# Moving work between the steps of an attention loop on one core: projection tiles, a table switch, a weight wait and a conversion

## The chip, the core and the metric

The kernel runs on one core of a Trainium2 chip. The core has five engines that run side by side and meet only at semaphores: TensorE (PE in the rows, matrix products; PEld is its loading of weights), VectorE (DVE), ScalarE (ACT), GpSimd (POOL) and SyncE (SP, which here only starts transfers). All of them work on one SBUF; TensorE writes its products into eight PSUM banks of 512 fp32 columns, and DVE and ACT read them from there. The metric is the time of one execution on the device in microseconds.

## What is computed

A sequence of 1024 tokens with 1024 features goes through two blocks of two layers each. The change touches only the second block, whose layer is, cut to what matters:

```python
h = rms_norm_2(h_res, norm_gain[li])
f_in, q, k, v, gate = jnp.split(h @ w_in[li], splits, axis=-1)
f_out = fourier_mixer(f_in, w_fourier[li])
q = apply_partial_rotary(rms_norm_2(q, q_norm_gain[li]), cos, sin)   # 4 heads, 2 components of 64
k = apply_partial_rotary(rms_norm_2(k, k_norm_gain[li]), cos, sin)
s = einsum('bqhcd,bkhcd->bhcqk', q, k) * scale
p = softmax(s)
o = einsum('bhqk,bkhd->bqhd', p[:, :, 0] - lam * p[:, :, 1], v)
a_out = rms_norm_2(o, subln_gain[li]) * (1.0 - lambda_init)
y = jnp.concatenate([f_out, a_out], axis=-1) * silu(gate)
h_res = h_res + y @ w_out[li]
```

Sixteen meta tokens stand ahead of the 1024, so the length is T2 = 1040. Everything is fp32 in accuracy: each product is made of three passes over operands that are split into a high part (fp32r) and the rest (high by high, high by low, low by high).

## The kernel before

**The attention loop.** In each of the two layers of the second block, four heads run one after the other. A head has nine query blocks (eight of 128 queries, the ninth of 16), and each block is one step, so a layer has 36 steps, `t = 9 * h + i`, and two more at the end. In a step TensorE makes the scores of one query block against all 1040 keys for both components: six score tiles of 346 or 348 keys, `scores2(t, 0)` to `scores2(t, 5)` (two matmuls each, L1373 and L1374), which rotate through three PSUM banks. A score tile can start only when DVE has emptied the one three before it. DVE empties each (`evacuate`, L2426: negated copy into SBUF with the row minimum), ACT takes the exponential with its sum (L1946), DVE combines the two components (`combine`, three instructions, L2434 to L2436), TensorE turns the result (`transposes2`, L1387), ACT copies the turned tiles out (L1912, L1914), and after three steps TensorE multiplies with the values (`values2`, L1396). The combine and the transposes belong to the step before: in step t, TensorE turns t - 1.

**Projection items.** The products that make q, k, v and the gate of the coming head are cut into thirds of the 1040 columns, called items: `k0 k1 k2`, `q0`, `v0`, `g0` and so on, 24 matmuls each (`third`, L1309), into two further PSUM banks that ACT empties. The table `STEPS2` says for each head and step which items TensorE makes: the first string of a pair goes between score tiles 2 and 3, the second goes after the transposes, or, where there is a second string, between two groups of the transposes (`turn_groups`). `k`, `q` and `w` belong to the next head, `v`, `g` and `vt` (the transposes of v) to this one. `y0` to `y5` in the last head are the first products with the output weights: `y0` and `y1` are the two halves of the first block of 16 rows. In step 0 of heads 1 to 3, the first item is made ahead of the waits for this head's keys and queries.

**The queries of the next head.** ACT makes the high part of the queries in two pieces (`high_queries(h, 0)` for the first 1024, `high_queries(h, 1)` for the last 16, L1892), DVE the low part (`low_queries`, L2417), and SP moves the high part across partitions (`stack_queries`, L600). DVE does `low_queries(h, 1)` in step 0 of head h, after the combine of the step before and before the first evacuate of the new head.

**The gate.** `gate_silu(h)` (L1871) loads the table that holds silu, applies it to 128x1040 values, and loads the exp and ln table again (L1872). For heads 1 and 2 it stands at the end of step 0 of the next head.

**The output product.** When the last gate item is made, POOL splits the eight tiles of the output weights into H (one CAST at L677 and four TENSOR_TENSOR at L680 per tile), and counts each finished tile in the semaphore `w_split`. The gated rows are converted block by block: `high_mixed(n)` on ACT (L1901, L1902), `low_mixed(n)` on DVE (L2458, L2459), then `product(n, dh)` on TensorE (L1331). Blocks 0 to 2 (`EARLY2 = 3`) are made as items `y0` to `y5`; block 3 is made by two calls in the two steps after the last head, block 4 and the rest after the loop.

## Time and profile before

| | us |
|---|---|
| median of three runs | 3544.5 |
| lowest and highest run | 3538.84 and 3548.97 |
| the profiled execution (it is the lowest of the three) | 3538.84 |
| its span in the trace | 3537.0 |
| TensorE busy | 3351.6 (95%) |
| VectorE busy | 2059.3 (58%) |
| ScalarE busy | 1568.5 (44%) |
| GpSimd busy | 1456.2 (41%) |

The page shows TensorE busy in nearly every slice of the span at a granted clock of 0.984 of full speed on average. A line number with the operation says which of the pieces above a row belongs to. The four heads of the first layer of this block run from 2354 us to 2757 us of the span; those of the second layer lie 692.97 us later, in the same pattern.

### The profile page before, as it was taken

What the parts mean: (1) busy time and instruction counts of PE and PEld (TensorE: products, weight loads), DVE (VectorE), ACT (ScalarE), POOL (GpSimd) and SP (SyncE); (2) the same over time, 40 slices, a digit from 0 to 9 for tenths busy, and PEclk for the clock granted to TensorE, in tenths of its full rate; (3) what the DMA queues carried; (4) which work ended last, traced back from release to release, by engine and by line L of the source; (5) the groups of instructions that cost most, each with busy time, mean ns of one, the idle gap of its engine ahead of it and who ended that gap; (6) DMA issues with size and microseconds to landing.
All of it is one profiled execution on the core that took longest, in us unless ns stands there. A gap on an engine that the chain in (4) does not pass through costs nothing.

```text
span 3537.0 us, 59949 instructions
## 1 busy us (share of the span) xinstructions
PE 3351.6 (95%) x18080; PEld 2723.0 (77%) x18080; DVE 2059.3 (58%) x5230; ACT 1568.5 (44%) x3221; POOL 1456.2 (41%) x1830
## 2 busy tenths in 40 slices
PE   8999999999999999999999999989998999899988
PEld 6888887666777888887666779977886799778866
DVE  5766665767256766665767254257665332576653
ACT  5545443444245545443444243145554331456542
POOL 6555564332624555564332621123344221333352
PEclk9999999999999999999999999999999999999999
DMA  5111112111321111112111322211112521111124
GB/s 151 37 31 36 30 36 58 45 37 31 101 90 51 37 31 36 30 36 57 46 37 31 101 90 72 67 45 28 46 53 65 162 76 60 41 40 32 53 82 147
DMA packets 217951, 206.47 MB, mean 58 GB/s; under 512 B 17949, under 2 KB 185261, under 8 KB 216669
## 3 DMA queue, kind: packets, MB, share of 16 engines
q1 hardware_dynamic: 197536, 137.80, 13.9%
q0 software_dynamic: 12208, 47.03, 3.8%
q10 hardware_dynamic: 7920, 18.19, 1.6%
q8 instruction: 136, 2.23, 0.3%
q14 instruction: 151, 1.23, 0.1%
HBM read 148.04 MB, written 37.01 MB: 52 GB/s over the span
## 4 chain that ended last, share of the span: by engine, by line
PE 71%; DVE 11%; issue 7%; ACT 4%; POOL 2%; DMA 2%; DVEq 1%; ACTq 0%; SPq 0%; POOLq 0%
PE banks L1024 24%; PE banks L1309 7%; PE banks L1193 5%; PE banks L1245 5%; PE banks L1217 4%; PE banks L1331 4%; PE banks L1396 3%; PE banks L1139 2%; PE banks L1149 2%; PE banks L1272 2%; PE banks L1161 2%; PE banks L1387 2%; PE banks L1062 1%; DVE BB L2112 1%; DVE SM L2264 1%
## 5 line engine op out<-in xcount | busy, mean ns | idle before, releaser
L1024 PE MATMUL banks<-H,whi 128*128 128x512 f32 x3200 | 1044.7, 408 | 4.9 <-ACT VT L1536 3.9
L1024 PEld LDWEIGHTS banks<-H,whi 128*128 128x128 f32 x3200 | 572.2, 188 | 183.8 <-issue 65.6
L1024 PE MATMUL banks<-H,wlo 128*128 128x512 f32 x1600 | 631.2, 395 | 0.0
L677 POOL CAST whi<-raw 128x1024 fp32r<-128x1024 f32 x150 | 165.0, 1100 | 924.4 <-PE banks L1024 383.1
L680 POOL TENSOR_TENSOR wlo<-raw,whi 128x256 fp32r<-128x256 f32 (+1 forms) x246 | 402.1, 1651 | 12.1
L1309 PE MATMUL banks<-H,whi 128*128 128x346 f32 (+1 forms) x1536 | 381.0, 331 | 10.0 <-DVEq L431 8.1
L1024 PEld LDWEIGHTS banks<-H,wlo 128*128 128x128 f32 x1600 | 301.3, 188 | 69.1
L2426 DVE TENSOR_SCALAR_CACHE_REDUCE SP<-banks 128x346 f32<-128x346 f32 (+3 forms) x432 | 201.1, 513 | 220.4 <-PE banks L1374 219.6
L1309 PEld LDWEIGHTS banks<-H,whi 128*128 128x128 f32 x1536 | 272.1, 193 | 17.2 <-issue 14.0
L1678 ACT ACTIVATE SM<-SM,stt 128x256 f32<-128x256 f32 (+1 forms) x256 | 124.7, 488 | 320.9 <-DVE stt L2269 320.9
L1309 PE MATMUL banks<-H,wlo 128*128 128x346 f32 (+1 forms) x768 | 250.7, 326 | 0.0
L2135 DVE TENSOR_TENSOR EX<-EX,QB 128x128 f32<-128x128 f32 (+1 forms) x448 | 242.2, 564 | 2.2 <-issue 0.3
L2248 DVE TENSOR_TENSOR SM<-banks,cst 128x512 f32<-128x512 f32 (+1 forms) x128 | 84.2, 657 | 187.2 <-PE banks L1139 187.2
L1245 PE MATMUL banks<-H,whi 128*128 128x346 f32 (+3 forms) x768 | 183.6, 324 | 3.2 <-DVE H L2065 2.0
L1373 PE MATMUL banks<-KM,QH 128*128 128x346 f32 (+3 forms) x432 | 160.4, 374 | 24.7 <-DMA QH<-QH 19.3
L1193 PE MATMUL banks<-H,CHI 128*128 128x512 f32 x512 | 164.6, 403 | 8.2 <-DVE CLO L2280 8.2
L1946 ACT ACTIVATE SP<-SP,st 128x1040 f32<-128x1040 f32 x144 | 166.3, 1158 | 12.9 <-DVE st L2489 12.5
L1217 PE MATMUL banks<-H,CHI 128*128 128x512 f32 x512 | 162.3, 398 | 1.5 <-DVE CLO L2280 1.5
L2145 DVE COPY AT<-banks 32x32 f32<-32x32 f32 (+1 forms) x384 | 76.4, 199 | 146.9 <-PE banks L1069 122.5
L680 POOL TENSOR_TENSOR H<-raw,H 128x256 fp32r<-128x256 f32 (+2 forms) x128 | 148.1, 1172 | 19.7 <-POOL H L677 18.1
L2135 DVE TENSOR_TENSOR EX<-EX,KB 128x128 f32<-128x128 f32 (+1 forms) x448 | 153.5, 369 | 2.0
L1309 PEld LDWEIGHTS banks<-H,wlo 128*128 128x128 f32 x768 | 148.0, 193 | 0.0
(311 smaller groups left out, 7291.0 us busy)
## 6 DMA issues: line engine op xcount, KB each, us to landing
raw<-in_w_in SPq DMA_DIRECT2D x148, 512.0 KB, 3.9
raw<-in_w_out SPq DMA_DIRECT2D x64, 256.0 KB, 2.6
XT<-x_resident POOLq DMA_DIRECT2D x18, 512.0 KB, 4.1
x_resident<-XT POOLq DMA_DIRECT2D x18, 512.0 KB, 2.9
raw<-in_w_out SPq DMA_DIRECT2D x18, 512.0 KB, 4.6
RQ<-QR SPq DMA_DIRECT2D x112, 64.0 KB, 2.0
XB<-x_resident POOLq DMA_DIRECT2D x14, 512.0 KB, 4.6
SR<-cat_resident SPq DMA_DIRECT2D x16, 448.0 KB, 3.6
```

The costliest lines, as they stand in the source:

```text
L677: link(nc.gpsimd.tensor_copy(hi, src))
L680: last = nc.gpsimd.tensor_tensor(lo[:, a:a + n], src[:, a:a + n], hi[:, a:a + n].bitcast(F32), ALU.subtract)
L1024: last = nc.tensor.matmul(bank(half if bk is None else bk), w[:, slot, k, :], H[:, part, a:a + 512], start=k == 0 and n == 0, stop=k == DT ...
L1193: last = nc.tensor.matmul(bank(s), c[:, t % 2, s, :], H[:, part, t * 512:t * 512 + 512], start=t == 0 and n == 0, stop=t == CT - 1 and n == 2)
L1217: last = nc.tensor.matmul(bank(s), c[:, th, t % 8, :], H[:, part, t * 512:t * 512 + 512], start=t == 0 and n == 0, stop=t == CT - 1 and n ...
L1245: last = nc.tensor.matmul(psum[item % 2][:, 0:n], w[:, slot, k, :], H[:, part, k * T2 + a:k * T2 + a + n], start=k == 0 and m == 0, stop=k ...
L1309: last = nc.tensor.matmul(bk[:, 0:n], w[:, slot, k, :], H[:, part, k * T2 + a:k * T2 + a + n], start=k == 0 and m == 0, stop=k == DT - 1 a ...
L1331: last = nc.tensor.matmul(bk[0:m, :], c[:, n % 2, t, 0:m], H[:, part, b:b + 512], start=t == 0 and i == 0, stop=t == CT2 - 1 and i == 2)
L1373: nc.tensor.matmul(bk, QH[:, c, q0:q0 + nq], KM[:, h % 2, c, a:a + n], start=True, stop=False)
L1946: last = nc.scalar.activation(SP[0:nq, t % 2, c, :], SP[0:nq, t % 2, c, :], ACT.Exp, scale=-1.0, bias=st[:, 8 + c:9 + c], accum_out=st[:, ...
L2135: return V.tensor_tensor(e, e, x, ALU.mult)
L2426: V.tensor_scalar(SP[0:nq, t % 2, c, a:a + n], psum[2 + k % 3][0:nq, 0:n], -1.0, None, ALU.mult, ALU.min, accum_out=st2[0:nq, t % 2, 3 * c ...
```

## The change

The table `STEPS2` moves items from step 0 of heads 1, 2 and 3: `k0` (head 1) and `v2` (head 2) go from between the score tiles of step 0 to those of step 1; `k0` of head 2, which stood there in step 1, goes between the groups of transposes; `v2` of head 3 stays in step 0 but goes behind score tile 5. TensorE makes all items of the first string ahead of the head's waits, which now is one item in each case. On ACT, `high_queries(h, 1)` goes from the end of a head to the start of the next, and `gate_silu` of heads 1 and 2 from the end of step 0 of the next head to the end of the head's own step 8. `weights_to` is gone: `mixed(n)` waits once for all eight tiles of output weights. `high_mixed(3)` and `low_mixed(3)` go from step 8 of the last head to step 36, behind the copies of the turned tiles on ACT and behind the combine on DVE. POOL drops its wait for the stacked queries ahead of the loads of the first three residual blocks, and SP starts the load of output weight tile 1 ahead of the last head's second `stack_queries`.

```diff
--- before.py
+++ after.py
@@ -188,9 +188,9 @@
 LOG_EXP = "natural_log_exp_and_others"
 PRO2 = "k0 k1 k2 q0 sk q1 q2 v0 sq v1 v2 vt g0 g1 g2"
 STEPS2 = [[("k0", ""), ("k1", ""), ("k2", ""), ("sk", "q0"), ("q1", "q2"), ("sq", ""), ("w0", ""), ("", ""), ("w1", "")],
-          [("v2 k0", ""), ("", ""), ("vt k1", "k2"), ("sk", "q0"), ("q1", "q2"), ("sq", "g0"), ("g1", ""), ("g2", ""), ("w0", "")],
-          [("v1 v2", ""), ("k0", ""), ("vt k1", "k2"), ("sk", "q0"), ("q1", "q2"), ("sq", "g0"), ("g1", ""), ("g2", ""), ("w0", "")],
-          [("v1 v2", ""), ("vt g0", "g1"), ("g2", ""), ("", ""), ("", ""), ("", ""), ("", "y0 y1"), ("", "y2 y3"), ("", "y4 y5")]]
+          [("v2", ""), ("k0", ""), ("vt k1", "k2"), ("sk", "q0"), ("q1", "q2"), ("sq", "g0"), ("g1", ""), ("g2", ""), ("w0", "")],
+          [("v1", ""), ("v2", "k0"), ("vt k1", "k2"), ("sk", "q0"), ("q1", "q2"), ("sq", "g0"), ("g1", ""), ("g2", ""), ("w0", "")],
+          [("v1", "v2"), ("vt g0", "g1"), ("g2", ""), ("", ""), ("", ""), ("", ""), ("", "y0 y1"), ("", "y2 y3"), ("", "y4 y5")]]
 EARLY2 = 3
 X_SLOT = (2, 0, 1, 2, 0, 1, 0, 1, 0)
 X_NTH = [X_SLOT[:_n].count(X_SLOT[_n]) for _n in range(9)]
@@ -636,8 +636,8 @@
                     stack_queries(h + 1, 0)
                     if 0 < h < HEADS2 - 2:
                         tile_in(n + 3)
+                out_in(1)
                 stack_queries(HEADS2 - 1, 1)
-                out_in(1)
                 store_head(HEADS2 - 2)
                 out_in(2)
                 out_in(3)
@@ -930,7 +930,6 @@
                     apart(pool)
 
                 pool.wait_ge(g("rp_ready"), L * 2 * HEADS2 + 2 * HEADS2)
-                pool.wait_ge(g("qd2_in"), (L + 1) * HEADS2 * 32)
                 apart(pool)
                 for n in range(EARLY2):
                     come(n)
@@ -1310,11 +1309,9 @@
                                                     start=k == 0 and m == 0, stop=k == DT - 1 and m == 2)
                     return last
 
-                def weights_to(t):
-                    pe.wait_ge(g("w_split"), DEPTH * W_A + L * W_B + W_B - CT2 + t + 1 + 2)
-
                 def mixed(n):
 
+                    pe.wait_ge(g("w_split"), DEPTH * W_A + L * W_B + W_B + 2)
                     pe.wait_ge(g("bcl_ready"), L * (ST + 1) + n + 1)
 
                 def product(n, dh, bk, tiles=range(CT2)):
@@ -1324,8 +1321,6 @@
                     if tiles[0] == 0:
                         mixed(n)
                     for t in tiles:
-                        if (n, dh) == (0, 0):
-                            weights_to(t)
                         b = t * D + dh * 512
                         for i, (c, part) in enumerate(((hi, 0), (hi, 1), (lo, 0))):
                             last = nc.tensor.matmul(bk[0:m, :], c[:, n % 2, t, 0:m], H[:, part, b:b + 512],
@@ -1403,8 +1398,9 @@
                     first, second = step_items2(t)
                     lump = lump2_of(t)
                     if i == 0 and 0 < h < HEADS2:
-                        item(*first[0])
-                        first = first[1:]
+                        for it in first:
+                            item(*it)
+                        first = []
                     if i == 0 and h < HEADS2:
                         pe.wait_ge(g("kd2_in"), (L * HEADS2 + h + 1) * 32)
                         pe.wait_ge(g("qd2_in"), (L * HEADS2 + h + 1) * 32)
@@ -1927,6 +1923,8 @@
                     first, second = step_items2(t)
                     lump = lump2_of(t)
                     nxt = h < HEADS2 - 1
+                    if i == 0 and 0 < h < HEADS2:
+                        high_queries(h, 1)
                     for it in first:
                         take(*it)
                     if lump:
@@ -1948,9 +1946,6 @@
                     if (h, i) == (HEADS2 - 1, 7):
                         act.wait_ge(g("proj_ready"), i0 + ITEM2[("y", h, 1)] + 1)
                         high_mixed(2)
-                    if (h, i) == (HEADS2 - 1, 8):
-                        act.wait_ge(g("s_ready"), (L * NS2 + NS2) * 6)
-                        high_mixed(EARLY2)
                     for it in second:
                         take(*it)
                     if rows_last:
@@ -1961,15 +1956,14 @@
                         high_keys(h + 1)
                     if i == 7 and nxt:
                         high_queries(h + 1, 0)
-                    if i == 8 and nxt:
-                        high_queries(h + 1, 1)
-                    if ("g", h, 2) in first + second and not nxt:
+                    if ("g", h, 2) in first + second and not nxt or i == 8 and h and nxt:
                         gate_silu(h)
-                    if i == 0 and 1 < h < HEADS2:
-                        gate_silu(h - 1)
                     if (h, i) == (HEADS2 - 1, 5):
                         high_mixed(0)
                         high_mixed(1)
+                    if t == NS2:
+                        act.wait_ge(g("s_ready"), (L * NS2 + NS2) * 6)
+                        high_mixed(EARLY2)
                 act.wait_ge(g("gate_ready"), L * GATES + GATES)
                 act.wait_ge(g("w_split"), DEPTH * W_A + L * W_B + W_B + 2)
 
@@ -2503,8 +2497,7 @@
                         output(h - 1, 2)
                     if i in (5, 8):
                         output(h, (i - 5) // 3)
-                    if (h, i) == (HEADS2 - 1, 8):
-                        low_mixed(EARLY2)
+                low_mixed(EARLY2)
                 low_mixed(EARLY2 + 1)
                 output(HEADS2 - 1, 2)
 
```

TensorE at the start of head 2 (step 0), before: the last score tile of the first three, and what follows. L1373 and L1374 are the two matmuls of a score tile, L1309 is a projection item.

```order
L1369 ISA
L1373 MATMUL banks<-KM,QH 128x346
L1374 MATMUL banks<-KM,QL 128x346
L1339 ISA
L1305 ISA
L1309 MATMUL banks<-H,whi 128x346 x2
L1309 MATMUL banks<-H,wlo 128x346
```

And now, where the same three kinds of instruction are L1368, L1369 and L1308:

```order
L1364 ISA
L1368 MATMUL banks<-KM,QH 128x346
L1369 MATMUL banks<-KM,QL 128x346
L1364 ISA
L1368 MATMUL banks<-KM,QH 128x346
L1369 MATMUL banks<-KM,QL 128x346
```

The item has left this place: score tile 3 stands right behind score tile 2.

ACT at the end of head 1 and the start of head 2, before: the exponentials of the 16 queries of step 8, then the last queries (QH), two items of v, and the copies of the turned tiles.

```order
L1946 ACTIVATE SP,st<-SP,st 16x1040 x2
L1886 ISA
L1888 ISA
L1892 CAST QH<-QN 64x16 x2
L1752 ISA
L1753 ACTIVATE VT<-banks 128x346
L1752 ISA
L1753 ACTIVATE VT<-banks 128x346
```

Now:

```order
L1944 ACTIVATE SP,st<-SP,st 16x1040 x2
L1866 ISA
L1867 ACT_TABLE_LOAD
L1867 ACTIVATE GB<-GB 128x1040
L1868 ACT_TABLE_LOAD
L1882 ISA
L1884 ISA
L1888 CAST QH<-QN 64x16 x2
L1748 ISA
L1749 ACTIVATE VT<-banks 128x346
```

Two table loads and the silu stand between the exponentials and the last queries. The same holds at the start of head 3; at the start of head 1 nothing stands between them.

ACT at the end of the last head, now: the copies of the turned tiles of the last step, then the conversion of block 3 (BHI<-SR and BHI<-GB), which stood ahead of the four copies and of two evacuations of y items before.

```order
L1905 ISA
L1908 COPY A2T<-banks 128x4x16
L1965 ISA
L1895 ISA
L1896 ISA
L1897 CAST BHI<-SR 128x896
L1898 CAST BHI<-GB 128x128
```

The conversion is the last thing that ACT does in step 36.

## Rows read from the trace of the kernel before

**Rows 1.** The page: the span, busy time and instructions of each engine.

```profile
span 3537.0 us, 59949 instructions
PE 3351.6 (95%) x18080; PEld 2723.0 (77%) x18080; DVE 2059.3 (58%) x5230; ACT 1568.5 (44%) x3221; POOL 1456.2 (41%) x1830
```

**Rows 2.** Timeline of TensorE, head 1, item, score tile 3: start us, us, operation.

```profile
2443.71 0.48 PE L1309 MATMUL banks<-H,whi 128*128 128x348 f32 x2
...
2447.53 0.32 PE L1373 MATMUL banks<-KM,QH 128*128 128x346 f32 x1
```

**Rows 3.** Timeline of DVE at the same place.

```profile
2443.25 2.08 DVE L2436 SCALAR_TENSOR_TENSOR SP<-SP,st 16x1040 f32<-16x1040 f32 x1
2445.26 1.40 DVE L2417 TENSOR_TENSOR QL<-QN,QH 64x16 fp32r<-64x16 f32 x2
2446.68 0.52 DVE L2426 TENSOR_SCALAR_CACHE_REDUCE SP<-banks 128x348 f32<-128x348 f32 x1
```

**Rows 4.** Timeline of ACT, head 2: last exponential, last queries, table switch.

```profile
2538.13 1.15 ACT L1946 ACTIVATE SP<-SP,st 16x1040 f32<-16x1040 f32 x1
2539.28 0.40 ACT L1892 CAST QH<-QN 64x16 fp32r<-64x16 f32 x2
...
2549.40 1.28 ACT L1871 ACT_TABLE_LOAD   x1
...
2551.78 1.28 ACT L1872 ACT_TABLE_LOAD   x1
```

**Rows 5.** Timeline of DVE, head 2: the last low queries and the first evacuations.

```profile
2541.66 0.34 DVE L2417 TENSOR_TENSOR QL<-QN,QH 64x16 fp32r<-64x16 f32 x2
2542.03 0.52 DVE L2426 TENSOR_SCALAR_CACHE_REDUCE SP<-banks 128x348 f32<-128x348 f32 x1
2542.48 0.52 DVE L2426 TENSOR_SCALAR_CACHE_REDUCE SP<-banks 128x348 f32<-128x348 f32 x1
```

**Rows 6.** Timeline of TensorE, head 2: score tile 3 of step 0; transposes of v.

```profile
2544.75 0.32 PE L1373 MATMUL banks<-KM,QH 128*128 128x346 f32 x1
...
2561.28 0.65 PE L1347 MATMUL banks<-cst,VT 128*128 128x128 f32 x4 [1.55 <-ACT rso L1753]
...
2562.71 0.59 PE L1309 MATMUL banks<-H,whi 128*128 128x346 f32 x2 [0.21 <-ACT VK L1753]
```

**Rows 7.** Timeline of TensorE, head 3: score tile 3 of step 0; transposes of v.

```profile
2647.24 0.32 PE L1373 MATMUL banks<-KM,QH 128*128 128x346 f32 x1
...
2656.29 0.27 PE L1347 MATMUL banks<-cst,VT 128*16 128x128 f32 x1 [0.94 <-ACT VK L1753]
```

**Rows 8.** Timeline of POOL: the first and the last of eight splits.

```profile
2672.48 1.04 POOL L677 CAST H<-raw 128x1024 fp32r<-128x1024 f32 x1 [28.92 <-PE banks L1309]
...
2706.10 4.16 POOL L680 TENSOR_TENSOR H<-raw,H 128x256 fp32r<-128x256 f32 x4
```

**Rows 9.** Timeline of TensorE: first and eighth weight tile of y0.

```profile
2705.20 0.63 PE L1331 MATMUL banks<-H,whi 128*16 128x512 f32 x2 [0.91 <-DVE wlo L2459]
...
2710.31 0.64 PE L1331 MATMUL banks<-H,whi 128*16 128x512 f32 x2
```

**Rows 10.** Timeline of ACT, DVE and TensorE at the last head's end.

```profile
2744.27 0.92 ACT L1901 CAST BHI<-SR 128x896 fp32r<-128x896 f32 x1
...
2754.07 0.47 ACT L1912 COPY A2T<-banks 128x64 f32<-128x64 f32 x2 [0.53 <-PE banks L1387]
...
2746.43 0.29 DVE L2459 TENSOR_TENSOR BLO<-GB,BHI 128x128 fp32r<-128x128 f32 x1
...
2754.23 0.73 PE L1331 MATMUL banks<-H,BHI 128*128 128x512 f32 x2
```

**Rows 11.** Stretches: busy of each engine, granted clock, DMA share, GB/s.

```profile
2420.00:2424.00 4.00, 3.95 (x17) 3.78 (x18) 2.56 (x12) 2.66 (x6) 3.62 (x6) 0.58 0.00 0
2562.00:2566.00 4.00, 3.56 (x14) 3.38 (x15) 1.17 (x1) 0.80 (x3) 0.00 (x0) 0.66 0.00 0
2638.00:2640.00 2.00, 2.00 (x17) 1.93 (x15) 1.97 (x6) 1.72 (x4) 0.00 (x0) 1.00 0.96 244
```

## The prediction, made before the changed kernel ran

> **What bounds the kernel now.** I read the page first: TensorE is busy 95% of the span, every other engine under 60% [rows 1]. So a microsecond costs time if it is put between two pieces of TensorE work, unless TensorE waits shortly behind it and the wait shrinks by as much. Then I read TensorE's timeline through the four heads of one layer and looked only at the idle times in brackets. Through heads 1 and 2 they are few and short but for one wait ahead of the transposes of v [rows 6], and in step 1 of each of these heads there is none. The second layer repeats the first with the same times, so each term below counts twice.
>
> **Step 0 of a head, the main part of the change.** At the start of a head DVE does the combine of the last step, then the low part of the last 16 queries, then empties the first score tile. Score tile 3 needs the bank of tile 0. In head 1 the item `k0` runs on TensorE from 2443.71 to 2447.53, 3.82 us [rows 2]. DVE begins to empty tile 0 at 2446.68 and takes a new tile every 0.45 us, the distance of the two evacuations at 2542.03 and 2542.48 [rows 3, 5]. So the bank is free at 2447.13. The item today fills a time in which TensorE can do nothing else for the scores, and it ends only 0.4 us after the bank is free.
>
> Without the item, TensorE waits from 2443.71 to 2447.13, 3.4 us, and tiles 4 and 5 then come at DVE's pace, another 0.3 (an estimate: two tiles at 0.45 instead of about 0.3). The item is not gone: it is made in step 1, where TensorE has no gap. **Head 1 loses 3.7 us** per layer.
>
> In heads 2 and 3 a second thing comes in. `gate_silu` now stands between the last exponentials and `high_queries(h, 1)`, and DVE waits for those queries before it empties anything. Its length is the distance from the start of the first table load to the end of the second: 2551.78 + 1.28 - 2549.40 = 3.66 us [rows 4]. The queries then start at 2539.28 + 3.66 = 2542.94 and end at 2543.34. DVE needs 0.37 for its low part, so the first evacuation begins at 2543.71 instead of 2542.03, and the bank is free at 2544.16 [rows 4, 5]. TensorE has been idle since 2544.75 - 3.82 = 2540.93 [rows 6]. That is 3.2 us, with 0.3 for DVE's pace 3.5. In head 3 the same instructions stand 102.5 us later (2647.24 against 2544.75 [rows 7, 6]), so the same 3.5 us.
>
> Something comes back in both. In head 2 the transposes of v wait 1.55 us for ACT, which still has the exponentials and rso ahead, and 0.21 follow before the next item [rows 6]. With `k0` behind the first transposes, ACT finishes the exponentials and rso while TensorE makes that item, so these 1.8 us go: **head 2 loses 1.7**. In head 3 the wait of 0.94 us ahead of the last transpose of v [rows 7] is there because ACT runs the table switch just before; moved, it goes: **head 3 loses 2.6** (3.5 - 0.9). The three heads cost 8.0 us per layer.
>
> On the table switch the two sources differ. The rows show the first load starting right at the end of the exponentials and no gap behind the first load, 1.28 us each. The Trainium skill (ScalarE: Activation LUTs, What ACT_TABLE_LOAD costs) adds a drain to each load, about 2.66 us per switch. By that, the queries of heads 2 and 3 would come 2.8 us later still, and four heads in all would add 11 us to the sum. The measured 3.66 us for both loads and the silu decides.
>
> **The wait for the output weights.** Today the product `y0` takes each weight tile as it comes. TensorE starts at 2705.20 and begins the eighth tile at 2710.31 [rows 9], right after POOL ends its last split at 2706.10 + 4.16 = 2710.26 [rows 8]. POOL's eight splits begin when the last gate item is done (2672.48) and take 37.8 us in a row, and nothing in the change makes them shorter or starts them earlier against TensorE. With a single wait for all eight tiles, `y0` starts at 2710.3: **5.1 us** lost per layer. All of `y0` and `y1` then follow, and the transposes behind them need nothing from the time won. `y0` cannot be overtaken, since everything behind it is queued on TensorE in order.
>
> **Block 3 of the gated rows.** TensorE starts `product(3, 0)` at 2754.23. Its operand was converted ten microseconds before (ACT from 2744.27, DVE done at 2746.72, a chain of 2.45 us). Now ACT does its part after the last copy, which ends at 2754.07 + 0.47 = 2754.54, so DVE is done at 2756.99 [rows 10]. **2.8 us** lost per layer. What follows (values, the other half, the later blocks) hangs on TensorE.
>
> **POOL's and SP's early transfers.** POOL now issues its three loads about when its last projection split ends, without waiting for the stacked queries, and SP the 512 KB weight tile right behind the stacked queries. In 2638 to 2640 us the 16 DMA engines are already 0.96 busy with the queries [rows 11], so the queries of head 3 land later. I cost it at nothing: they may land up to about 3 us later, since the scores of step 0 then wait for DVE anyway. If that cover is gone it costs up to 3 us per layer. The Trainium skill (DMA: Bandwidth & Descriptors, Issuing engines are not separate DMA queues) says that transfers of several engines interleave on the same 16 DMA engines; by it the transfers share rather than queue, and the sum stays.
>
> **TensorE's clock.** After a wait the granted clock falls to 1.2 GHz for some microseconds. The stretch 2420 to 2424, behind two waits, has a mean of 0.58, so 4 x 0.42 = 1.7 us are lost; 2562 to 2566, behind the wait for ACT in head 2, has 0.66, so 1.4 us [rows 11]. The change adds five waits per layer. The bounds for each are 0 and 1.7 (a wait of 1.55 in head 2 had a price, 0.94 in head 3 had none that I can see). I take 1.7 for the longest (5.1 us) and 1.25 for the other four, since the first 0.9 us behind a wait in step 0 go at DVE's pace at either clock. The drop in head 2 goes with its wait, -1.4. Together 1.7 + 4 x 1.25 - 1.4 = 5.3 per layer.
>
> **Sum.** Per layer 8.0 + 5.1 + 2.8 = 15.9, with the clock 21.2; twice, 42.4. On the profiled execution of 3538.84 us this gives **3581 us**. That execution is the lowest of three and 5.7 us under their median of 3544.5, so the run taken may well lie a few us above. About 0.3% (11 us) is what a measurement of this kernel can tell from no change.
>
> **The rivals.**
> 1. *The clock stays up.* TensorE's granted clock doesn't fall behind the new waits, or falls while DVE sets the pace. For it: I saw no price behind the wait of 0.94 us. Against it: 1.55 us cost 1.4. It gives 3538.8 + 2 x (15.9 - 1.4) = 3568, and if the heads give back more behind them, down to 3558. Chance 0.18.
> 2. *The queries of head 3 or the table switch come later than their rows,* as transfers collide at 0.96 share, or DVE slows: in head 1 its last low queries take 1.40 us where head 2 has 0.34 [rows 3, 5]. Three to six us more at two heads of each layer give 3593 to 3605. Chance 0.10.
> 3. *ACT and DVE set the pace, TensorE only follows.* The items in step 0 would then be filler, step 1 would have room for them, and the waits at `y0` and block 3 would be made up before the next exchange with DVE. For it: the score loop does wait on DVE, and the relief on ACT (1.8 + 0.9 us, and 1.4 of clock) is real. Then nothing is added and 2 x 4.1 = 8.2 us go: 3531, not slower than before. It decides if TensorE has over 3.7 us of idle time in step 1 of each head; the timeline shows none, and 95% busy speaks against it. Chance 0.03 for faster, 0.04 for within 0.3%.
> 4. *The edits don't do what they say.* The order of instructions shows that they do; no chance of its own.
>
> **How the numbers follow.** The forecast has 0.65, rival 1 0.18, rival 2 0.10, rival 3 0.07. The range from 3562 to 3597 holds the forecast with the clock between nothing and 1.7 for each wait and small errors of the head terms, most of rival 1 and the lower part of rival 2, and leaves out about 0.2. Slower by over 0.3%: 0.93; within 0.3%: 0.04; faster: 0.03.
>
> **What would show it.** In the timeline of TensorE after: score tile 3 of step 0 with an idle time of 3.2 to 3.4 us ahead of it, released by DVE's evacuation, at heads 1, 2 and 3; a wait of about 6 us (5.1 + 0.9) ahead of `y0`, put down to POOL; 2.8 us ahead of `product(3, 0)`, put down to DVE; no wait of 1.55 us at the transposes of v of head 2. In the windows behind these waits, a granted clock of 0.5 to 0.7. It would be wrong if the stretch from the start of head 1 to `y0` were not longer by about 8 us than before, or if the waits were there and the span grew by much less than their sum.

## The result and the profile after

| | before | after |
|---|---|---|
| median of the runs compared, us | 3546.7 (4 runs) | 3599.7 (4 runs) |
| lowest and highest, us | 3538.84 and 3550.31 | 3597.12 and 3603.02 |
| the profiled execution, us | 3538.84 | 3603.49 |
| mean granted clock of TensorE | 0.984 | 0.974 |

The ratio is 1.0153, with a 95% interval from 1.0137 to 1.0169. The changed kernel is slower by 53 us by the medians, 54 by the ratio. The prediction said slower, by 42 us to 3581; the time lies just above its range, which ended at 3597.

The page of the changed kernel, its span and busy times, to be held against [rows 1]:

```profile
span 3601.6 us, 59973 instructions
PE 3382.7 (94%) x18080; PEld 2745.5 (76%) x18080; DVE 2055.1 (57%) x5230; ACT 1568.3 (44%) x3221; POOL 1454.6 (40%) x1830
```

DVE, ACT and POOL did the same work as before. TensorE made the same 18080 matmuls, yet was busy 31.1 us longer. That is not more work but the same at a lower clock, and it is already half of the 64.6 us by which the two spans of the profiles differ. The other half must be idle time. The waits of TensorE in the changed kernel, grouped (total us, times, longest us), show where:

```profile
PE banks L1368 <- DMA QH<-QH: 27.4, 4, 9.7
PE banks L1368 <- DVE SP L2420: 17.6, 8, 3.4
PE banks L1326 <- POOL H L680: 12.3, 2, 6.2
PE banks L1326 <- DVE BLO L2453: 6.4, 4, 2.8
```

The same view of the kernel before has fewer of them:

```profile
PE banks L1373 <- DMA QH<-QH: 19.3, 2, 9.7
PE banks L1373 <- DVE SP L2426: 5.2, 6, 1.8
PE banks L1331 <- DVE wlo L2459: 1.8, 2, 0.9
```

Since everything comes twice (two layers), two waits for POOL's splits are new and two for a DMA at the queries, the waits for DVE at the score tiles have grown from 5.2 to 17.6 us, and those for block 3 (BLO) now stand among the large ones. In the order of time, in the first layer (TensorE's timeline: start us, us, operation, idle time before it and its releaser):

```profile
2446.28 0.66 PE L1368 MATMUL banks<-KM,QH 128*128 128x346 f32 x1 [3.37 <-DVE SP L2420]
...
2551.26 0.43 PE L1368 MATMUL banks<-KM,QH 128*128 128x346 f32 x1 [3.39 <-DVE SP L2420]
...
2573.91 0.27 PE L1342 MATMUL banks<-cst,VT 128*16 128x128 f32 x1 [0.33 <-ACT VK L1749]
...
2656.95 0.42 PE L1368 MATMUL banks<-KM,QH 128*128 128x348 f32 x1 [4.19 <-DMA QH<-QH]
...
2727.09 1.03 PE L1326 MATMUL banks<-H,whi 128*16 128x512 f32 x2 [6.18 <-POOL H L680]
...
2781.46 1.22 PE L1326 MATMUL banks<-H,BHI 128*128 128x512 f32 x2 [2.83 <-DVE BLO L2453]
```

These are the five waits of the forecast, in their places: score tile 3 in heads 1 and 2, the start of head 3, `y0`, and `product(3, 0)`. The wait of 1.55 us at the transposes of v of head 2 [rows 6] has gone, and 0.33 is left. Only the fourth row differs from what was expected. Head 3 waits 4.19 us for a DMA, at its first score tile (348 keys), and not 3.2 for DVE at tile 3.

The 0.66 us of the first row already tell of the clock: at full clock, a matmul of 346 keys takes 0.32 in a row [rows 2] and 0.43 as the first behind a wait (below). The stretches behind the five waits (us from and to; busy of PE, PEld, DVE, ACT, POOL; granted clock, DMA share, GB/s):

```profile
2446.00:2450.00 4.00, 3.73 (x17) 3.31 (x18) 2.84 (x13) 0.90 (x4) 0.99 (x2) 0.54 0.40 118
2450.00:2454.00 4.00, 4.00 (x14) 3.39 (x13) 3.40 (x9) 2.09 (x4) 0.00 (x0) 0.61 0.05 13
2551.00:2555.00 4.00, 3.74 (x18) 3.05 (x19) 2.65 (x13) 1.19 (x4) 0.00 (x0) 0.64 0.02 2
2555.00:2559.00 4.00, 4.00 (x12) 3.30 (x11) 3.68 (x9) 1.80 (x4) 0.00 (x0) 0.51 0.00 0
2657.00:2659.00 2.00, 2.00 (x9) 1.73 (x10) 1.41 (x6) 0.00 (x0) 0.00 (x0) 0.73 0.05 4
2659.00:2661.00 2.00, 2.00 (x11) 1.59 (x10) 1.73 (x7) 0.33 (x2) 0.00 (x0) 0.50 0.00 0
2661.00:2663.00 2.00, 2.00 (x8) 2.00 (x9) 0.01 (x1) 1.98 (x4) 0.00 (x0) 0.50 0.00 0
2663.00:2665.00 2.00, 2.00 (x9) 2.00 (x8) 0.00 (x0) 0.47 (x2) 0.00 (x0) 0.56 0.00 0
2727.00:2731.00 4.00, 3.91 (x10) 1.37 (x11) 2.68 (x7) 2.40 (x4) 0.00 (x0) 0.50 0.30 83
2731.00:2735.00 4.00, 4.00 (x15) 1.49 (x14) 1.02 (x1) 0.00 (x0) 0.00 (x0) 0.75 0.13 38
2781.00:2785.00 4.00, 3.54 (x8) 2.82 (x9) 0.41 (x2) 0.00 (x0) 0.58 (x2) 0.50 0.82 271
2785.00:2789.00 4.00, 4.00 (x13) 3.13 (x12) 0.00 (x0) 0.00 (x0) 0.00 (x0) 0.67 0.35 106
```

At 0.50 TensorE runs at 1.2 GHz, the lower of its two levels. A stretch of 4 us at 0.54 loses 4 x 0.46 = 1.8 us. Added up behind each wait: 3.4 in head 1, 3.4 in head 2, 3.4 in head 3, 3.0 at `y0`, 3.3 at block 3 (3.1 without the 0.46 us that still belong to the wait), in all 16.3 us in this layer. [Rows 11] had been read as 1.4 and 1.7 for one wait.

Two more things stand in the stretches. In head 1 the clock falls once more, behind a wait of 1.57 us at the transposes of v that the kernel before has too (1.58 us), where it costs nothing. First the kernel before, then the changed one:

```profile
2462.00:2466.00 4.00, 4.00 (x27) 4.00 (x27) 0.22 (x1) 0.13 (x1) 0.00 (x0) 1.00 0.00 0
2466.00:2470.00 4.00, 4.00 (x28) 3.93 (x28) 3.31 (x9) 3.22 (x6) 0.00 (x0) 1.00 0.00 0
```

```profile
2466.00:2470.00 4.00, 3.57 (x15) 3.07 (x14) 1.62 (x2) 1.34 (x4) 0.00 (x0) 0.60 0.00 0
```

And in the second layer the waits at `y0` (6.12 us) and at block 3 (2.83 us) are as long as in the first, but only about half as much clock is lost behind them, 1.5 and 1.7 us:

```profile
3457.00:3461.00 4.00, 3.73 (x11) 1.36 (x12) 3.05 (x5) 2.14 (x4) 0.14 (x1) 0.62 0.36 95
3461.00:3465.00 4.00, 4.00 (x19) 1.62 (x17) 0.53 (x1) 0.59 (x1) 0.00 (x0) 1.00 0.09 26
3508.00:3512.00 4.00, 1.74 (x6) 1.46 (x7) 1.29 (x2) 0.88 (x2) 1.78 (x3) 0.91 0.38 140
3512.00:3516.00 4.00, 4.00 (x13) 3.15 (x13) 0.00 (x0) 0.00 (x0) 0.00 (x0) 0.67 0.80 237
```

**Where the time went.** TensorE's timeline can be cut at the starts of the groups of `values2`, which stand at the same place of the program in every kernel. Where nothing in it changed, such a stretch repeats within 0.25 us from kernel to kernel, most of them within 0.05. The one of `y0` does not: it draws 34.3 to 36.5 us. The stretches of the first layer, summed by part, us:

| part | before | after | longer by |
|---|---|---|---|
| head 1, from `values2` in step 7 of the head before to `values2` in its step 4 | 58.64 | 66.38 | 7.7 |
| head 2, the same | 68.38 | 71.74 | 3.4 |
| head 3, the same | 65.65 | 72.36 | 6.7 |
| `y0`, `y1` | 34.52 | 42.05 | 7.5 |
| the last head's end and block 3 | 41.01 | 46.62 | 5.6 |

That is 31.0 us in the first layer, and 28.3 in the second; the first is a dear draw, since with POOL's wait or SP's order put back (below) the stretches of `y0` and block 3 read 40.5 to 40.7 and 45.4 to 45.6 us in both layers, though neither edit changes the order of work there. All other stretches are equal, but for the one between the two layers: it draws 318 to 328 us in any kernel, also in two that differ nowhere near it, and it took 6.3 us more in this profile of after than in that of before. So the two profiled executions are 64.6 us apart where the medians are 53 apart.

### The profile page after: what moved, and what is told of

It is laid out like the page before. It is cut to its first block, busy times and chain, and to the rows that moved or that the text cites. A ratio compares the mean times of both kernels' runs of the same rounds, so it can differ in the third digit from the quotient of the medians.

```text
span 3601.6 us, 59973 instructions
## 1 busy us (share of the span) xinstructions
PE 3382.7 (94%) x18080; PEld 2745.5 (76%) x18080; DVE 2055.1 (57%) x5230; ACT 1568.3 (44%) x3221; POOL 1454.6 (40%) x1830
## 4 chain that ended last, share of the span: by engine, by line
PE 72%; DVE 11%; issue 7%; ACT 4%; DMA 2%; POOL 2%; DVEq 1%; ACTq 0%; SPq 0%; POOLq 0%
PE banks L1023 24%; PE banks L1308 7%; PE banks L1192 5%; PE banks L1244 5%; PE banks L1326 4%; PE banks L1216 4%; PE banks L1391 3%; PE banks L1138 2%; PE banks L1271 2%; PE banks L1148 2%; PE banks L1061 2%; PE banks L1160 2%; PE banks L1382 1%; DVE BB L2106 1%; PE banks L1368 1%
## 5 line engine op out<-in xcount | busy, mean ns | idle before, releaser
L1308 PE MATMUL banks<-H,whi 128*128 128x346 f32 (+1 forms) x1536 | 385.1, 334 | 9.9 <-DVEq L431 8.1
L1308 PEld LDWEIGHTS banks<-H,whi 128*128 128x128 f32 x1536 | 275.1, 195 | 17.4 <-issue 14.0
L1308 PE MATMUL banks<-H,wlo 128*128 128x346 f32 (+1 forms) x768 | 252.2, 328 | 0.0
L1368 PE MATMUL banks<-KM,QH 128*128 128x346 f32 (+3 forms) x432 | 166.0, 386 | 45.3 <-DMA QH<-QH 27.4
L1308 PEld LDWEIGHTS banks<-H,wlo 128*128 128x128 f32 x768 | 149.3, 194 | 0.0
```

The lines of the kernel that those rows point to most:

```text
L1308: last = nc.tensor.matmul(bk[:, 0:n], w[:, slot, k, :], H[:, part, k * T2 + a:k * T2 + a + n], start=k == 0 and m == 0, stop=k == DT - 1 a ...
L1368: nc.tensor.matmul(bk, QH[:, c, q0:q0 + nq], KM[:, h % 2, c, a:a + n], start=True, stop=False)
```

## The experiments

The theory: the five waits are sized as forecast and the excess is the clock behind them. The rival: the excess is the transfers that were started early, and the way in which they push the queries of head 3.

**TensorE kept busy during the waits.** Matmuls on constants into a bank that is free fill the five waits: 5 behind score tile 2 in heads 1 and 2, 6 ahead of head 3's waits, 9 ahead of `y0` and 4 ahead of `product(3, 0)`. Nothing else is changed.

```diff
+                def idle_work(bk, count):
+                    for _ in range(count):
+                        nc.tensor.matmul(bk[:, 0:384], cc(C_ONES), cst[:, 0:384], start=True, stop=True)
...
+                        if h == HEADS2 - 1:
+                            pe.wait_ge(g("proj_free"), i0 + free + 1)
+                            idle_work(psum[free % 2], 6)
...
+                    if i == 0 and 0 < h < HEADS2 - 1:
+                        pe.wait_ge(g("proj_free"), i0 + free + 1)
+                        idle_work(psum[free % 2], 5)
...
+                            idle_work(bk, 9)
...
+                        idle_work(psum[0], 4)
```

> The changed kernel with TensorE kept at work during its five new waits of each layer: 5 or 6 fp32 matmuls of 384 columns on constants, into a free bank, where score tile 3 (heads 1 and 2) or the queries (head 3) are awaited, 9 ahead of y0, 4 ahead of product(3, 0). They are about as long as the waits, so no wait is shortened; only the clock behind it can change. Theory (each new wait costs about 3 us more in lowered clock, as the windows behind them show 0.50 to 0.75 over 8 us): about 26 us faster than the changed kernel, 3574. Rival (the clock costs 1.25 to 1.7 per wait, as the prediction took it, and the missing 12 us lie elsewhere): 8 to 11 us faster, 3590.

Measured 3575.6 us, ratio 1.0088 [1.0075, 1.0102], 24 us faster than the changed kernel with 58 matmuls more (each has two records, so that the five of head 1 read x10). Its mean clock is 0.987. TensorE's timeline in head 1, and in a second fence the stretches behind it:

```profile
2447.83 3.39 PE L1398 MATMUL banks<-cst 128*128 128x384 f32 x10
2451.37 0.43 PE L1370 MATMUL banks<-KM,QH 128*128 128x346 f32 x1 [0.15 <-DVE SP L2434]
```

```profile
2452.00:2456.00 4.00, 3.94 (x25) 3.29 (x25) 3.08 (x15) 2.64 (x6) 0.09 (x1) 1.00 0.44 131
2456.00:2460.00 4.00, 4.00 (x21) 3.50 (x21) 2.29 (x3) 0.35 (x2) 0.00 (x0) 1.00 0.00 0
```

The score tile comes just as late (3.39 + 0.15 us instead of 3.37), but at a clock of 1.00. Against the kernel before, the five parts now lose 3.8, 0.6, 3.9, 5.0 and 2.9 us: 16.1 in the first layer instead of 31.0. The clock is therefore 14.9 us in the first layer (12.7 in the second, by the same table). By part it is 3.9, 2.7, 2.9, 2.6 and 2.7 us, in the second layer 4.0, 2.7, 3.1, 1.2 and 1.6. The matmuls cannot save anything but clock, so this part is shown and not only argued. It is near the 16.3 us summed from the stretches, but not the same thing: in heads 2 and 3 some 0.6 us of the 3.4 do not show in the time, and head 1 holds the further lowered stretch at 2466 us, which here stands at 1.00. At `y0` the split into work and clock is uncertain by about 2 us, which is what this stretch draws by itself.

**One part of the change undone at a time.** The table of the items and TensorE's `first` list, as before:

```diff
-                        for it in first:
-                            item(*it)
-                        first = []
+                        item(*first[0])
+                        first = first[1:]
```

> The changed kernel with the old table of items (and the old rule that only the first item of a string is made ahead of the head's waits); everything else as changed. Theory (a filler taken out of step 0 costs its whole length plus the clock): head 1 gives back 7.7 us, head 2 about 3.4, head 3 about 1 since its wait for the queries' transfer stays: 24 us faster over two layers, 3576. Rival (the clock is cheap): 13 us, 3587. Rival (ACT and DVE pace the heads): nothing, 3600.

Measured 3576.5, 1.0087 [1.0071, 1.0102]: the table is worth 23 us, the largest part.

The single wait for the weights:

```diff
-                    pe.wait_ge(g("w_split"), DEPTH * W_A + L * W_B + W_B + 2)
...
+                        if (n, dh) == (0, 0):
+                            weights_to(t)
```

> The changed kernel with the wait for the output weights per tile again. Theory: 5.1 us of wait and 2.1 to 2.5 of clock per layer go, 14 to 15 us, 3585. Rival (clock cheap): 10 to 12. Rival (made up before the next exchange): nothing.

Measured 3587.0, 1.0123 [1.0108, 1.0139]: 13 us.

The conversion of block 3, back in step 8 on both engines:

```diff
+                    if (h, i) == (HEADS2 - 1, 8):
+                        act.wait_ge(g("s_ready"), (L * NS2 + NS2) * 6)
+                        high_mixed(EARLY2)
...
+                    if (h, i) == (HEADS2 - 1, 8):
+                        low_mixed(EARLY2)
```

> The changed kernel with the conversion of block 3 in step 8 of the last head again. Theory: 2.8 us of wait and 2.8 of clock per layer, 11 us faster, 3589. Rival (clock cheap): 8 us or less.

Measured 3594.9, 1.0138 [1.0123, 1.0154]: 5 us, where 11 were expected. The stretch itself does what was expected: it is 40.99 us long, as before the change, where the changed kernel takes 46.62 (and 41.18 for 45.42 in the second layer), so 9.9 us less in both. The difference from the medians is within what the stretch between the layers draws from run to run. I go by the stretches, and what the part is worth in a median stays open between 5 and 10 us.

ACT's order, undone: the last queries at the end of a head and `gate_silu` of heads 1 and 2 in the next head.

```diff
-                    if i == 0 and 0 < h < HEADS2:
-                        high_queries(h, 1)
...
-                    if ("g", h, 2) in first + second and not nxt or i == 8 and h and nxt:
+                    if i == 8 and nxt:
+                        high_queries(h + 1, 1)
+                    if ("g", h, 2) in first + second and not nxt:
                         gate_silu(h)
+                    if i == 0 and 1 < h < HEADS2:
+                        gate_silu(h - 1)
```

> The changed kernel with ACT's old order at the start of a head (the last 16 queries at the end of a head, the table switch with the gate at the end of step 0 of the next). Theory: in head 2 DVE is released 1.8 us earlier, so the wait ahead of score tile 3 falls from 3.4 to about 1.6 and the clock behind it stays up (the wait of 2.79 us in another run left it at 1.00); in head 3 the wait for the queries' transfer stays, and 0.6 us at the transposes of v come back: about 3 us per layer, 3593. Rival (the switch hides behind the combine anyway): no change, 3600.

Measured 3595.2, 1.0137 [1.0118, 1.0155]: some 4 us. The wait in head 2 is less than half as long (TensorE's timeline):

```profile
2553.87 0.43 PE L1368 MATMUL banks<-KM,QH 128*128 128x346 f32 x1 [1.56 <-DVE SP L2422]
```

The stretches behind it:

```profile
2556.00:2558.00 2.00, 2.00 (x10) 1.97 (x10) 1.30 (x7) 1.82 (x5) 0.00 (x0) 0.63 0.00 0
2558.00:2560.00 2.00, 2.00 (x6) 1.42 (x6) 1.49 (x5) 1.98 (x3) 0.00 (x0) 0.52 0.00 0
```

So 1.8 us of the wait is the table switch ahead of the queries, and 1.56 stays from the item that has left. This shorter wait costs 2 x 0.37 + 2 x 0.48 = 1.7 us of clock, half of the price of one of 3.4. That the clock would stay up behind it, as was expected, was wrong.

**The table alone, in the kernel before.** The first diff of this group reversed, on the kernel before.

> The kernel before with the new table of items alone (and all items of a first string ahead of the head's waits). Theory: head 1 loses its 7.7 us (wait of 3.4 and clock), heads 2 and 3 have waits of about 1.6 us since no table switch stands ahead of the queries, and win 1.9 back at the transposes of v in head 2: 9 to 10 us per layer, 3564 to 3566. Rival (all three heads lose the same as in the changed kernel): 14 to 17 us per layer, 3575 to 3580.

Measured 3567.5, 1.0065 [1.0049, 1.008], with waits of 3.38 us in head 1 and 1.52 and 1.56 in heads 2 and 3, a little over the 3564 to 3566 expected. The heads are 11.1 us longer per layer, and `y0` another 1.9 by the dearer of its draws. By the medians both directions agree: 21 and 23 us.

**The early transfers.** Four runs. POOL's wait for the stacked queries put back into the changed kernel:

```diff
+                pool.wait_ge(g("qd2_in"), (L + 1) * HEADS2 * 32)
```

> The changed kernel with POOL's wait for the stacked queries ahead of its three loads again; SP's early weight tile stays. Theory (POOL's 1.06 MB share the DMA engines with the queries of head 3, so these land late, but behind that wait DVE's late release stands): the wait of 4.2 us ahead of head 3's scores goes or shrinks below 1, a wait of about 3 us ahead of score tile 3 comes instead, and 2 to 5 us are won over two layers: 3596. Rival (the transfer is all that holds head 3): 14 us, 3586.

Measured 3597.4, 1.0147 [1.0131, 1.0163], so next to nothing: head 3 waits 3.40 us for DVE in place of 4.19 for the DMA. SP's order put back:

```diff
-                out_in(1)
                 stack_queries(HEADS2 - 1, 1)
+                out_in(1)
```

> The changed kernel with SP's weight tile behind the second stacking of queries again; POOL's early loads stay. Theory: the wait for the queries of head 3 shrinks by 1 to 2 us (0.5 of some 2.4 MB less on the DMA engines), the time by 0 to 3 us: 3598. Rival (the weight tile is what delays the queries): the wait of 4.2 us goes.

Measured 3590.7, 1.0135 [1.0118, 1.0153]. This was a miss: 9 us won where 2 were expected. TensorE's timeline at the start of head 3:

```profile
2655.98 0.42 PE L1368 MATMUL banks<-KM,QH 128*128 128x348 f32 x1 [2.79 <-DMA QH<-QH]
...
2657.54 0.42 PE L1368 MATMUL banks<-KM,QH 128*128 128x346 f32 x1 [0.34 <-DVE SP L2420]
```

The stretches there, in the same kernel:

```profile
2656.00:2660.00 4.00, 3.66 (x21) 2.80 (x21) 3.22 (x15) 1.45 (x7) 0.00 (x0) 1.00 0.29 74
2660.00:2664.00 4.00, 4.00 (x28) 3.75 (x27) 0.00 (x0) 2.77 (x6) 0.00 (x0) 1.00 0.15 59
```

The one wait of 4.19 us has become two, of 2.79 and 0.34, with three score tiles between them, and the granted clock stays at 1.00 behind both. The wait is shorter by 1 us only; the other 2.5 us per layer are the clock that never fell. This is the profiled execution, 3586.9 us. Another took 3587.1, and two took 3594.4 and 3596.1 at a lower mean clock (0.976 instead of 0.978), so whether the clock stays up behind these waits each time is not shown. Both transfers undone:

> The changed kernel with both early transfers undone (POOL waits for the stacked queries, SP's weight tile behind the second stacking). Theory: the queries of head 3 land in time, but DVE's late release then makes one wait of 3.4 us ahead of score tile 3, behind which the clock falls; so it is no better than POOL's wait alone, 3595 to 3598, and worse than SP's order alone (3591), where two waits of 2.8 and 0.3 us left the clock up. Rival (the transfers cost what the wait of 4.2 us and its clock amount to): 3586.

Measured 3600.3, 1.0157 [1.0142, 1.0173], no better than the changed kernel and a little over the 3595 to 3598 expected. The queries land earlier, and DVE's late release makes one wait of 3.39 us out of it, so that head 3 takes nearly as long as in the changed kernel (71.9 us for 72.4). And POOL's early loads alone, in the kernel before (the added line above taken out there):

> The kernel before with one line less: POOL does not wait for the stacked queries ahead of its three loads. Theory: the queries of head 3 land some 4 us later than TensorE needs them, in a place that had no wait: 3 to 7 us per layer with the clock, 6 to 14 in all, 3553 to 3561. Rival (the cover named in the prediction holds, they land in time): no change, 3547.

Measured 3555.7, 1.0025 [1.0013, 1.0038]. With the item still in its place, head 3 waits for the queries (TensorE's timeline):

```profile
2648.42 0.66 PE L1372 MATMUL banks<-KM,QH 128*128 128x348 f32 x1 [3.02 <-DMA QH<-QH]
```

The stretch behind it:

```profile
2648.00:2652.00 4.00, 3.58 (x14) 3.58 (x15) 1.58 (x6) 0.00 (x0) 0.00 (x0) 0.59 0.39 131
```

That is 3.0 us of wait and 1.6 of clock (1.4 without the 0.42 us that still belong to the wait). Head 3 is 4.2 us longer per layer, of which 4.5 are lost at its start and 0.3 given back; `y0` is at 36.5 us in both layers, the dearer draw. POOL's three loads alone hold back the queries, and these had next to no cover in the kernel before. There POOL, whose loads wait for the queries, is released at 2641.70 us, and TensorE starts the first score tile of head 3 at 2642.47, 0.8 us later, without a wait (timelines of POOL and TensorE before):

```profile
2641.70 0.55 POOL L914 DMA_DIRECT2D XT<-x_resident  x1 [6.81 <-DMA QH<-QH]
...
2642.47 0.32 PE L1373 MATMUL banks<-KM,QH 128*128 128x348 f32 x1
```

**A version that is faster than both.** The kernel before has idle time at the transposes of v in each head, and these can be filled with the item that stands behind them; the table switch goes one step later in head 3.

```diff
-          [("v2 k0", ""), ("", ""), ("vt k1", "k2"), ...
-          [("v1 v2", ""), ("k0", ""), ("vt k1", "k2"), ...
+          [("v2 k0", ""), ("", ""), ("k1 vt", "k2"), ...
+          [("v1 v2", ""), ("k0", ""), ("k1 vt", "k2"), ...
...
-                    if i == 0 and 1 < h < HEADS2:
+                    if (h, i) in ((2, 0), (3, 1)):
                         gate_silu(h - 1)
```

> The kernel before with two edits of its own: in step 2 of heads 1 and 2 the item k1 stands ahead of the transposes of v instead of behind, and the table switch with the gate of head 2 goes from the end of step 0 to the end of step 1 of head 3. Theory (the waits for ACT at the transposes of v go, 2.1 us in heads 1 and 2 and 1.2 in head 3, and 1.5 of clock in head 2): 5 to 6.5 us per layer, 10 to 13 in all, 3534 to 3537. Rival (the waits only move to the next exchange): no change.

Measured 3529.1, 0.9955 [0.9939, 0.9972]: some 16 us faster than the kernel before and 70 faster than the changed one. The expectation was 3534 to 3537; its six executions lie in two groups, 3524 to 3525 and 3534 to 3538, and I did not find out why. TensorE's timeline at the transposes of v in head 1:

```profile
2464.90 0.85 PE L1347 MATMUL banks<-cst,VT 128*128 128x128 f32 x5 [0.19 <-ACT QN L1753]
```

And the stretch of head 2 that answers to one of [rows 11]:

```profile
2562.00:2566.00 4.00, 3.81 (x27) 3.28 (x26) 2.12 (x4) 1.85 (x5) 0.00 (x0) 1.00 0.00 0
```

The waits of 1.58 and 1.55 us in heads 1 and 2 are 0.19, and the stretch that stood at 0.66 in [rows 11] stands at 1.00. Head 1 is 2.0 us shorter per layer, head 2 3.6 and head 3 0.7. The stretch of `y0` takes 36.5 us in the first layer and 34.3 in the second, where the kernel before has 34.5 in both; I did not find out which of the two it draws when. The stretches are 4.3 us shorter in the first layer and 6.4 in the second.

Then the same with TensorE kept busy in the waits that are left (ahead of head 0, in steps 6, 30 and 32; 26 matmuls per layer):

```diff
+                    if t == 0:
+                        idle_work(("k", 1, 0), 14)
...
+                    if t == 30:
+                        idle_work(("o", 3, 0), 2)
...
+                    if t == 6:
+                        idle_work(("o", 0, 1), 2)
+                    if t == 30:
+                        idle_work(("o", 3, 0), 4)
+                    if t == 32:
+                        idle_work(("y", 3, 0), 4)
```

> The kernel with the new order of before_new_order, and fp32 matmuls on constants into a free bank where TensorE waited already in the kernel before: 14 ahead of the first scores of head 0 (wait of 9.6 us), 2 ahead of the transposes in step 6, and in head 3 2 and 4 in step 30 and 4 in step 32. No wait is shortened by them. Theory (the clock is what a wait costs beyond its length, here too): 2 us at the first place and 1.5 to 2.5 at each of the other three per layer, less where DVE sets the pace: 4 to 6 per layer, 3517 to 3521. Rival (DVE sets the pace behind these waits, so a faster TensorE gains nothing, or the matmuls overrun the waits): 3529 or above.

Measured 3530.7, 0.9963 [0.995, 0.9977], no gain. It won 1.4 us in head 0 and 1.5 in head 3, and lost it all at the output weights (TensorE's timeline):

```profile
2706.28 0.61 PE L1331 MATMUL banks<-H,whi 128*16 128x512 f32 x1 [5.11 <-POOL H L680]
```

TensorE now comes to `y0` before POOL has split the weights, and `y0` with its stretch grows from 36.5 to 40.1 us. POOL's splits [rows 8] are the next bound.

## Why the prediction was right and where it was wrong

**The waits, right but one.** Head 1 was to lose 3.7 us and lost 3.8 with the clock kept up; `y0` 5.1 and 5.0; block 3 2.8 and 2.9. The idle times stand in the rows as 3.37 and 3.39 (forecast 3.2 to 3.4), 6.18 (about 6) and 2.83 (2.8). Head 2 was to lose 1.7 less 1.4 of clock given back, so 0.3, and lost 0.6. The one that was wrong is head 3's (below).

**The table switch, right.** The queries of head 2 were to come 3.66 us later. ACT's timeline of the changed kernel at the same place of head 3:

```profile
2652.02 1.28 ACT L1867 ACT_TABLE_LOAD   x1
2653.31 1.07 ACT L1867 ACTIVATE GB<-GB 128x1040 f32<-128x1040 f32 x1
2654.40 1.28 ACT L1868 ACT_TABLE_LOAD   x1
2655.69 0.42 ACT L1888 CAST QH<-QN 64x16 fp32r<-64x16 f32 x2
```

From 2652.02 to 2655.69 it is 3.67 us, each operation starting within 0.02 us of the end of the one before. The Trainium skill (ScalarE: Activation LUTs, What ACT_TABLE_LOAD costs) gives about 2.66 us for a switch with its drain; two of them and the 1.07 us of the silu would make 6.4 us, an estimate from that figure. The trace does not agree: no drain stands between these rows.

**TensorE's clock: the term of the sum that was mis-sized.** It was set at 5.3 us per layer. The five new waits were given 1.7 + 4 x 1.25 = 6.7; by the experiment with TensorE kept busy they cost 14.9 in the first layer and 12.7 in the second. That is 8.2 and 6.0 us too little, 14 in all, out of the 17 us by which the layers grew more than the forecast (59.3 for 42.4). The other 3 us are work, most of them in head 3. Against the measured median the forecast looks 18.7 us low, and 7.9 of these are its base, since the profiled execution lies that far under the median of the compared runs.

Two readings went wrong. The stretch 2562 to 2566 in [rows 11] ends before the clock is back (2566 to 2568 still stands at 0.82), so it shows 1.4 where 1.7 were lost. And the prices of 1.4 and 1.7 belong to waits of 1.55 and 1.78 us, and were put on waits of 2.8 to 6.2 us as if length did not matter; the wait of 1.56 us above again costs 1.7, and those of 3.4 have 3.4 us of lowered clock behind them. The 0.45 us taken off each of four waits for DVE's pace were not at fault: in heads 2 and 3 about 0.6 did not show in the time. The deeper trouble is that one price per wait does not hold: the same wait at `y0` cost 2.6 and 1.2 us in the two layers, the one at block 3 2.7 and 1.6, and the old wait of 1.57 us in head 1 became dear only in the changed kernel. What decides it is not shown.

**Transfers at no cost: the second step that failed.** The prediction cost them "at nothing: they may land up to about 3 us later, since the scores of step 0 then wait for DVE anyway". Head 3 waited 4.19 us for the queries instead of 3.2 for DVE, and lost 3.9 instead of 2.6 us of work (3.5 in the second layer). The bound named for it, up to 3 us if the cover is gone, holds: 1.3 and 0.9. What I had not seen is that in the kernel before there was only 0.8 us of cover; POOL's loads alone cost 4.2 us per layer there. The three edits at head 3 do not add: with POOL's loads held back, or both transfers, it waits 3.4 us for DVE; with the table undone it still loses 5.3 us of 6.7; and SP's edit undone helped mostly by clock, in the profiled execution, where it split the wait in two.

**The rivals.** Rival 1 (the clock stays up, 3558 to 3568) fell: the kernel that has this by force still takes 3575.6. Rival 2 (the queries of head 3 later, 3593 to 3605) named the time that came, and one of its causes, but its mechanism gives only 1.3 and 0.9 us of work in the two layers; that it came so near was luck. Rival 3 (ACT and DVE set the pace) fell with the first stretch: the items in step 1 lengthen it by their full length, 58.64 to 62.44 us in head 1 with the clock kept up.

**The sum again.** With the measured terms: work 16.1 and clock 14.9 in the first layer, 15.6 and 12.7 in the second, in all 59.3 us between the same two points of the profiles. The medians give 53 to 54. The 6 us between are not settled. Several stretches draw other lengths from one execution to the next without any change in them: the one between the layers by up to 10 us, the start of the second block by up to 7 (its first `values2` begins between 2387 and 2394 us in these traces), `y0` by 2. They are enough for it.

## What to carry to other kernels

A piece of work that fills a wait costs nothing where it stands, and its whole length where it is moved to a place without a gap. Ahead of a change that adds waits to an engine that is nearly always busy, price the clock behind each new wait from waits of the same length, over the whole stretch until the clock is back, and not from one window; and give it a range, since the same wait cost 1.2 us in one layer and 2.6 in the other. Here the clock came to twice what was forecast for it. Where several things are late at the same place, undo them together as well as one by one, since the next one is only just behind.

## What the runs showed of the hardware

- The price of a wait in clock does not follow from its length alone. Behind waits of 1.55 to 1.8 us, 1.7 us were lost in several places, but nothing behind the one of 1.58 us in head 1 of the kernel before; behind 3.4 us, 3.4 (all by the stretches); behind 6.18 and 6.12 us, 3.0 and 1.5; behind 2.83 us, 3.1 in one layer and 1.7 in the other; behind one of 3.02 us, 1.4; behind 2.79 us, followed by three score tiles and 0.34, nothing, with 1.00 in every stretch after it (the profiled execution). The clock can also fall some us after the end of a shorter wait (2556 for the one that ended at 2553.87), or at once, as behind the long one in head 1.
- Matmuls whose results nobody reads, put into a wait, won 24 us of 3600.
- The early transfers of POOL and SP, at a DMA share of 0.98 to 1.08 of the 16 engines, made the queries of the next head land late. The median time from issue to landing of their two transfers of 256 KB was 3.4 us in the kernel before, 7.6 with POOL's loads early and 8.3 in the changed kernel. The stretches of the changed kernel ahead of head 3:

```profile
2652.00:2654.00 2.00, 0.76 (x5) 0.47 (x3) 1.93 (x4) 1.97 (x2) 0.00 (x0) 1.00 1.08 215
2654.00:2656.00 2.00, 0.00 (x0) 0.00 (x0) 0.35 (x1) 1.96 (x4) 0.00 (x0) 1.00 0.98 172
```
